# A hybrid decoder block on 8 cores: the state space moved into the attention's loop, and the three head groups joined block by block

## Chip, cores and metric

The kernel runs on 8 cores of one Trainium2 chip, the same program on each, two of the 16 sequences (2 x 2048 tokens) to a core, and no core talks to another. The metric is the device time of the slowest core in microseconds. A core has TensorE (PE in the profile, PEld its weight loads), VectorE (DVE), ScalarE (ACT), GpSimd (POOL), and SyncE (SP), which here only starts DMAs. Each engine works through its own instructions in order and waits on semaphores.

## What is computed

One decoder block: a norm, two token mixers side by side, a gated sum, and a feed-forward network with two more norms.

```
h = rmsnorm(x);  proj = h @ w_in            # q,k,v of 12 heads, u (512), two gates (2 x 1024)
q, k = partial_rope(q), partial_rope(k)
for each of 3 groups of 4 heads, (window, dilation) = (128,1), (512,4), (2048,16):
    tokens are regrouped by residue mod dilation; causal band of 128 keys;
    s = q k^T / 8;  m = max s;  p = exp(s - m);  l = sum p;  o = p v / l;  lse = m + log l
attn = sum over groups of softmax(lse) * o          # 4 heads x 64
x_t = a x_{t-1} + B u_t (complex, 64 states a group);  y = gelu(Re(C x) + d u)
ssm  = (y @ w_a) * sigmoid(y @ w_b)
x = x + (gate0 * (attn @ w_attn_out) + gate1 * ssm) @ w_out
x = x + (silu(h2 @ w_gate) * (h2 @ w_up)) @ w_down,  h2 = rmsnorm(x)
out = rmsnorm(x)
```

## The kernel before

For each of its two sequences q a core runs three stages, B, C and D; then one feed-forward stage takes all 32 token tiles. Each stage has one function for each engine (pe_b, act_b, dve_b, pool_b, sp_b and so on), and the order of the work is the order in which these functions write instructions: it is laid out by hand, with a semaphore for each handover. The functions *_all (L1504 to L1563) string the stages together.

**Stage B, attention.** 48 blocks of 128 queries, 16 to a group (`BLOCKS`, L30). All engines loop over the block number ix. TensorE's loop body (L634 to L653) is, for block ix: scores(ix), transp(ix+1), pt(ix-1), proj(ix+3), pv(ix-1): the projection of q, k, v (16 matmuls, L566 and L570) runs three blocks ahead, the products with v one behind. A block whose n is above 0 has a previous block's keys too, so 256 columns a head, else 128. ACT evacuates the projection (L668 to L675), takes the exponentials of four heads (L685, `Exp` with the negative maximum as bias) and copies the block's result (L697). DVE copies transposed q, k (L735), takes maxima of two score banks (L750) and negates them in one operation (L754), and copies the transposed probabilities (L762, L764). GpSimd turns q and k (rope, L865 to L869). Results of groups 0 and 1 are stored by SP to the DRAM buffer `att` (L908) with their maxima; for each block of group 2 SP loads the two matching pieces (L920), and DVE joins the three: `differ` and `combine` (L768 to L809), twelve dependent small operations, after ACT's `weights` (L543). TensorE transposes the result (L537) and ACT copies it into `attn_fm` (L551); the last four of these run inside stage C.

In sequence 0, stage B also norms the 16 token tiles (act_a, dve_a, pe_a: L481 to L511) and sets up the state space: powers of a and the input matrices ahead of the loop (`dve_setup_powers`, which from L312 waits for `s_bc_in`, the tables loaded at L249 to L252), then for each of 8 octets of channels a product on DVE (Q_AT), one on GpSimd, transposes and small matmuls on TensorE, copies on ACT, and stores of the matrices to DRAM. Tables of block numbers (Q_AT to TOUT_AT, L457 to L465) say in which block each step is written: from block 9 on, three blocks to an octet.

**Stage C, state space.** pe_c projects u in 16 steps of 8 matmuls through two alternating banks (L990), transposes it (L1000), and goes through the 8 octets: `gs` (L1014), then `yout` (L1029 to L1034), and after every second one transposes (L1045). ACT copies the projections (L1065) and applies Gelu (L1071). DVE copies (L1078), multiplies (L1088, L1090), adds (L1103), scans (L1112), multiplies twice (L1119), and copies the output (L1095). SP loads 1280 KB of matrices and 512 KB of tables for each octet from DRAM into three buffers (sp_c, L955).

**Stage D, gates and output.** 4 token blocks of 512: for each of 8 channel chunks two gates, the attention's output and the two halves of the state space's (L1181 to L1205), then the output projection (L1220 to L1228) and the residual (L1286). Weights come on GpSimd's queue (load_dp, L1141; L1138). SP loads the residual tile tt+3 once tile tt is written (`if tt >= 1 and tt + 3 < 16: load(tt + 3)`, L1165). Of the next stage the first norm tiles are written between (HOOKS, LATER). In the D of sequence 0, GpSimd starts the two later q, k, v weights of sequence 1 once TensorE has finished the last gate product (L1526 to L1528).

**Feed-forward.** Blocks of 512 tokens through 22 chunks (L1478, L1483; ACT's Silu L1419; DVE L1456), then the down projection (L1499). Before its first product DVE waits for the landing of every store to `x1buf`, as its result tile `actb` lies where the residual tiles lay (L1445).

PSUM has eight banks; stage B uses all of them, and stage C others than those that the tail of B still needs. SBUF is laid out by hand: `at(name, kb, ...)` puts each tile at a fixed place, and stages reuse each other's places.

Of the kernel before, what the change touches and what calls it, by code (L numbers as in the profile page):

```python
# [50 lines left out]
def build_program():  # L51
# [31 lines left out]
    with ExitStack() as top:  # L83
# [31 lines left out]
        def at(name, kb, cols, dt=BF16):  # L115
# [15 lines left out]
        wqs = [at(f"wg{i}", kb, 8 * 768) for i, kb in enumerate((92, 0, 12))]  # L131
        W3s = [w_[:].rearrange("p (k c) -> p k c", k=8) for w_ in wqs]
        vaug = [at(f"vaug{i}", 24 + 0.53125 * i, 260) for i in range(6)]
        qktm = [at(f"qktm{i}", 27.25 + i, 512) for i in range(3)]
        qkT = [at(f"qkT{i}", 30.25 + i, 512) for i in range(3)]
        prob = [at(f"prob{i}", 33.25 + 2 * i, 1024) for i in range(2)]
        probT = [at(f"probT{i}", 37.25 + 2 * i, 1024) for i in range(2)]
        ob = [at(f"ob{i}", 41.25 + 1.0625 * i, 264, F32) for i in range(4)]
        q8 = [at(f"q8{i}", 45.5 + 0.5 * i, 128, F32) for i in range(3)]
        rp = [[at(f"rp{i}_{k}", 47 + 0.5 * (2 * i + k), 128, F32) for k in range(2)] for i in range(3)]  # L140
        smask = at("smask", 50, 512)
        ag = [at(f"ag{i}", 51 + 3.125 * i, 3 * 264, F32) for i in range(4)]
        prod = at("prod", 63.5, 768, F32)
        attm = [at(f"attm{i}", 66.5 + 0.5 * i, 256) for i in range(2)]
        nb = [at(f"nb{i}", 67.5 + 0.0625 * i, 4, F32) for i in range(2)]
        cm = at("cm", 67.625, 4, F32)
        cd = [at(f"cd{i}", 67.6875 + 0.0625 * i, 12, F32) for i in range(2)]
        cl = at("cl", 67.8125, 12, F32)
        cden = at("cden", 67.875, 4, F32)
# [15 lines left out]
        KB = at("KB", 129.25, 256)  # L165
        mrow = at("mrow", 138, 128, F32)
        s_ds = at("s_ds", 138.5, 128, F32)
        E = at("E", 68, 4 * NJ * 16, F32)
        te = at("te", 72.25, 4 * NJ * 16, F32)
        Qb = at("Qb", 63.5, 1024)  # L170
        MO = [at(f"MO{i}", kb, 2560) for i, kb in enumerate((187, 78))]
# [4 lines left out]
        wus = at("wus", 70, 8 * 512)  # L176
        Y = at("Y", 0, 8192)
        U = at("U", 16, 8192)
        P1 = [at(f"P1{i}", 32 + i, 512) for i in range(2)]
        P2 = [at(f"P2{i}", 34 + i, 512) for i in range(2)]  # L180
        tab = [[at(f"tab{j}{k}", 36 + 4 * j + 2 * k, 512, F32) for k in range(2)] for j in range(3)]
        m1 = [at(f"m1{i}", 48 + 2 * i, 512, F32) for i in range(2)]
        m2 = [at(f"m2{i}", 52 + 2 * i, 512, F32) for i in range(2)]
        zz = [at(f"zz{i}", 56 + 2 * i, 512, F32) for i in range(2)]
        mats = [at(f"mats{i}", kb, MAT_W) for i, kb in enumerate((60, 78, 88))]


        dpw = [at(f"dpw{i}", kb, 26 * 256) for i, kb in enumerate((104, 117, 0, 13))]
# [12 lines left out]
                for i, kb in enumerate((130, 104, 117, 0, 13, 139, 147, 155, 163, 171, 179))]  # L201
# [40 lines left out]
        def sp_setup_in(e):  # L242
            for dst, src in ((lam[:], s_lam), (cst[:], c_cst), (jv[:], c_jv)):
                e.dma_start(out=dst, in_=src).then_inc(sg["s_par_in"], 16)
            e.dma_start(out=identb[:], in_=c_ident).then_inc(sg["ident_in"], 16)
            e.dma_start(out=gain0[:], in_=gains[0:1, :].partition_broadcast(128)).then_inc(sg["ident_in"], 16)

# [136 lines left out]
        def pe_mats_turn(e, o):  # L384
            e.wait_ge(sg["s_q"], o + 1)
            if o == 0:
                e.wait_ge(sg["a_evac"], 16)
            else:
                e.wait_ge(sg["s_kact"], o)
                e.wait_ge(sg["s_kdve"], o)  # L390
# [1282 lines left out]
```

## Time and profile before

| | |
|---|---|
| median of 3 runs | 2407.64 us (2403.0 to 2408.46) |
| the profiled execution | 2408.11 us; its slowest core spans 2406.6 us |
| spans of the 8 cores | 2380.3 to 2406.6 us |
| mean granted TensorE clock of the slowest core | 0.940 |
| busy: PE, DVE, ACT, POOL | 85%, 42%, 36%, 10% of the span |

On the slowest core the stages of sequence 0 begin at 57 us (first transposes), 420 (C) and 544.5 (D), those of sequence 1 at 826, 1082 and 1201.5; the feed-forward network begins at 1461.7. All times are counted from the span's start. In the stretches below the columns after the length are PE, PEld, DVE, ACT and POOL in this order, then the clock that the throttle granted to TensorE as a share of 2.4 GHz, the share of the 16 DMA engines that was busy, and what they moved. A group of instructions shows its count, the busy time of all, the mean of one in ns, and the idle time of its engine just before with what ended it.

### The profile page before, as it was taken

What the parts mean: (1) busy time and instruction counts of PE and PEld (TensorE: products, weight loads), DVE (VectorE), ACT (ScalarE), POOL (GpSimd) and SP (SyncE); (2) the same over time, 40 slices, a digit from 0 to 9 for tenths busy, and PEclk for the clock granted to TensorE, in tenths of its full rate; (3) what the DMA queues carried; (4) which work ended last, traced back from release to release, by engine and by line L of the source; (5) the groups of instructions that cost most, each with busy time, mean ns of one, the idle gap of its engine ahead of it and who ended that gap; (6) DMA issues with size and microseconds to landing.
All of it is one profiled execution on the core that took longest, in us unless ns stands there. A gap on an engine that the chain in (4) does not pass through costs nothing.

```text
span 2406.6 us, 36434 instructions; the slowest of 8 cores (2380.3 to 2406.6 us)
## 1 busy us (share of the span) xinstructions
PE 2046.2 (85%) x12040; PEld 1065.8 (44%) x12040; DVE 1013.1 (42%) x1802; ACT 864.7 (36%) x1746; POOL 246.6 (10%) x484
## 2 busy tenths in 40 slices
PE   0777676759999599867599995999999999999998
PEld 0454343444444266635444442444444444444443
DVE  2576557354555255673544541223232323232322
ACT  2556545212454266652122521323232323232321
POOL 0244632000000133310000002000000000000000
PEclk9998888869999799978699998999999999999999
DMA  8312245438223701113472269420211111111101
GB/s 177 91 55 92 75 133 107 124 140 170 89 96 114 178 30 51 49 42 124 144 176 70 89 120 205 84 88 27 79 36 70 44 62 53 53 61 45 62 27 53
DMA packets 77525, 215.71 MB, mean 90 GB/s; under 512 B 15008, under 2 KB 36512, under 8 KB 71072
## 3 DMA queue, kind: packets, MB, share of 16 engines
q1 hardware_dynamic: 70000, 166.72, 20.8%
q0 software_dynamic: 7344, 46.66, 11.3%
q8 instruction: 103, 1.69, 0.3%
q14 instruction: 78, 0.64, 0.1%
HBM read 205.75 MB, written 57.39 MB: 109 GB/s over the span
## 4 chain that ended last, share of the span: by engine, by line
PE 70%; DVE 9%; DMA 6%; issue 5%; ACT 4%; SPq 3%; POOL 1%; DVEq 1%; ACTq 0%; POOLq 0%
PE bank L1499 13%; PE bank L1483 13%; PE bank L1478 12%; PE bank L1181 5%; PE bank L566 4%; PE bank L1186 4%; PE bank L1228 3%; PE bank L1205 2%; PE bank L1200 2%; PE bank L570 2%; PE bank L990 2%; SPq L450 1%; DVE ob L750 1%; PE bank L1195 1%; PE bank L591 1%
## 5 line engine op out<-in xcount | busy, mean ns | idle before, releaser
L1478 PE MATMUL bank<-h2fm,wgu 128*128 128x512 bf16 x1408 | 334.0, 380 | 14.8 <-DVE xres L1286 14.8
L1483 PE MATMUL bank<-h2fm,wgu 128*128 128x512 bf16 x1408 | 333.9, 380 | 10.5 <-DVE actb L1456 10.5
L1499 PE MATMUL bank<-wd,actb 128*128 128x512 bf16 x1408 | 308.6, 379 | 0.0
L1456 DVE TENSOR_TENSOR actb<-silu,bank 128x512 bf16<-128x512 f32 x176 | 120.9, 688 | 439.5 <-PE bank L1483 409.8
L1419 ACT ACTIVATE silu<-bank 128x512 f32<-128x512 f32 x176 | 105.1, 597 | 419.1 <-PE bank L1478 405.7
L1478 PEld LDWEIGHTS bank<-h2fm,wgu 128*128 128x128 bf16 x1408 | 137.9, 98 | 182.2 <-issue 16.9
L1483 PEld LDWEIGHTS bank<-h2fm,wgu 128*128 128x128 bf16 x1408 | 138.0, 98 | 177.9 <-issue 12.9
L566 PE MATMUL bank<-wg,h_fm 128*128 128x512 bf16 x768 | 205.0, 415 | 3.6 <-ACT qktm L670 2.3
L1499 PEld LDWEIGHTS bank<-wd,actb 128*128 128x128 bf16 x1408 | 136.6, 98 | 159.5
L685 ACT ACTIVATE prob<-bank,nb 128x256 bf16<-128x256 f32 (+1 forms) x384 | 133.0, 432 | 146.8 <-DVE nb L754 146.2
L750 DVE TENSOR_REDUCE ob<-bank 128x2 f32<-128x512 f32 (+1 forms) x128 | 77.1, 644 | 142.4 <-PE bank L600 139.8
L1181 PE MATMUL bank<-h_fm,dpw 128*128 128x512 bf16 x512 | 123.5, 385 | 1.0 <-ACT sA L1245 1.0
L566 PEld LDWEIGHTS bank<-wg,h_fm 128*128 128x128 bf16 x768 | 88.6, 124 | 78.8 <-issue 29.9
L1186 PE MATMUL bank<-h_fm,dpw 128*128 128x512 bf16 x512 | 121.1, 379 | 0.0
L1344 ACT ACTIVATE junkf<-xr 128x1024 bf16<-128x1024 f32 x32 | 33.8, 1056 | 225.9 <-DVE xr L1437 225.9
L505 PE MATMUL bank<-identb,htm 128*128 128x128 bf16 x256 | 21.6, 233 | 96.2 <-DVE htm L495 70.3
L570 PE MATMUL bank<-wg,h_fm 128*128 128x256 bf16 x768 | 102.9, 278 | 0.0
L1437 DVE TENSOR_TENSOR xr<-bank,xr 128x512 f32<-128x512 f32 x64 | 44.2, 690 | 136.8 <-PE bank L1499 136.8
L1228 PE MATMUL bank<-wos,mrg 128*128 128x512 bf16 x384 | 91.9, 402 | 10.0 <-DVE xres L1286 10.0
L570 PEld LDWEIGHTS bank<-wg,h_fm 128*128 128x128 bf16 x768 | 85.5, 120 | 26.4 <-issue 5.8
L865 POOL TENSOR_TENSOR rp<-q,ropec 128x128 f32<-128x128 f32 x96 | 52.9, 551 | 345.1 <-ACT qktm L670 345.1
L1268 DVE TENSOR_TENSOR sE<-sE,bank 128x512 f32<-128x512 f32 x64 | 44.0, 688 | 93.1 <-ACT sE L1249 93.1
(195 smaller groups left out, 2839.1 us busy)
## 6 DMA issues: line engine op xcount, KB each, us to landing
mats<-ssm_mats SPq DMA_DIRECT2D x16, 1280.0 KB, 6.6
xst<-x SPq DMA_DIRECT2D x32, 512.0 KB, 6.2
xres<-x SPq DMA_DIRECT2D x32, 512.0 KB, 5.7
x1buf<-xres SPq DMA_DIRECT2D x32, 512.0 KB, 3.8
xf<-x1buf SPq DMA_DIRECT2D x32, 512.0 KB, 3.9
xr<-x1buf SPq DMA_DIRECT2D x32, 512.0 KB, 3.4
out<-xr SPq DMA_DIRECT2D x32, 512.0 KB, 2.6
dpw<-wdp POOLq DMA_DIRECT2D x8, 1664.0 KB, 17.9
```

The costliest lines, as they stand in the source:

```text
L566: e.matmul(bQK[:, :], lhsT=hblk[:, kc, :], rhs=W3[:, kc, 0:512], start=kc == 0, stop=kc == 7)
L570: ins = e.matmul(bV[:, 0:256], lhsT=hblk[:, kc, :], rhs=W3[:, kc, 512:768], start=kc == 0, stop=kc == 7)
L685: ins = e.activation(out=prob[ix % 2][:, h * 256:(h + 1) * 256][:, cols], in_=bS2[h % 2][:, (h // 2) * 256:(h // 2 + 1) * 256][:, cols], f ...
L750: ins = e.tensor_reduce(out=mx[:, par, :], in_=bS2[par][:, :].rearrange("p (j k) -> p j k", j=2)[:, :, lo:256], axis=mybir.AxisListType.X, ...
L1181: ins = e.matmul(bG0[:, :], lhsT=W[:, kc, cs], rhs=H3[:, kc, tsl], start=kc == 0, stop=kc == 7)
L1186: ins = e.matmul(bG1[:, :], lhsT=W[:, 8 + kc, cs], rhs=H3[:, kc, tsl], start=kc == 0, stop=kc == 7)
L1228: ins = e.matmul(bO[half][:, :], lhsT=MG3[:, kc, i * 128:(i + 1) * 128], rhs=WO3[:, kc, half * 512:(half + 1) * 512], start=kc == 0, stop= ...
L1419: e.activation(out=silu[m % 2][:], in_=banks[m % 2][:, :], func=AF.Silu).then_inc(sg["f_silu"], 1)
L1456: e.tensor_tensor(out=AC3[:, c, :], in0=silu[m % 2][:], in1=banks[2 + m % 2][:, :], op=ALU.mult).then_inc(sg["f_act"], 1)
L1478: ins = e.matmul(banks[m % 2][:, :], lhsT=W[:, kc, cs], rhs=H2[:, kc, :], start=kc == 0, stop=kc == 7)
L1483: ins = e.matmul(banks[2 + m % 2][:, :], lhsT=W[:, 8 + kc, cs], rhs=H2[:, kc, :], start=kc == 0, stop=kc == 7)
L1499: ins = e.matmul(bF[k % 3][:, :], lhsT=AC3[:, c, i * 128:(i + 1) * 128], rhs=WDF[c][:, half * 512:(half + 1) * 512], start=c == 0, stop=c ...
```

## The change

The state space has no stage of its own any more. Its steps are written into the attention's loop at half-block times t = 2 ix and 2 ix + 1: TensorE calls `pe_c(2*ix)` after transp and `pe_c(2*ix+1)` after proj, ACT `act_c(2*ix)` after its exponentials and `act_c(2*ix+1)` at the end of its body, DVE `dve_c(2*ix)` ahead of ptcopy and `dve_c(2*ix+1)` at the end. A step that TensorE writes at t is taken up by ACT and DVE at t+1, the scan at t+2. Tables give the times, the first entry for sequence 0, the second for sequence 1:

```diff
+        U_AT = [{32 + i: i for i in range(16)}, {8 + i: i for i in range(16)}]
+        UT_AT = [{48 + 2 * o: o for o in range(8)}, {24 + o: o for o in range(8)}]
+            def half_of(j):
+                return 66 + (8 * j) // 5 if q_ == 0 else 32 + 2 * j
...
+        def c_bank(q, i):
+            return bC[1] if q == 0 else bC[i % 2]
+        def pe_c(e, q, t):
+            if t in U_AT[q]:
+                i = U_AT[q][t]
...
+                if q == 0 and i >= 1:
+                    e.wait_ge(sg["c_u"], q * 16 + i)
+                if q == 1 and i >= 2:
+                    e.wait_ge(sg["c_u"], q * 16 + i - 1)
+                for kc in range(8):
+                    ins = e.matmul(c_bank(q, i)[:, :], lhsT=HS[:, kc, i, :], rhs=WU3[:, kc, :], start=kc == 0, stop=kc == 7)
```

So the 20 steps of matrices and outputs (8 gs, 8 yout, 4 transposes) stand in blocks 33 to 48 of sequence 0 and one to a block in 16 to 35 of sequence 1. They share two banks, bC (bank 6, which the setup uses in sequence 0 before, and bank 7), so a step waits for what DVE and ACT read of the one before:

```diff
+                if o == 0:
+                    e.wait_ge(sg["c_ucopy"], q * 8 + 8)
...
+                elif o == 1:
+                    e.wait_ge(sg["c_m"], 2 * n)
+                elif o % 2 == 0:
+                    e.wait_ge(sg["c_gelu"], 2 * (n - 1))
+                else:
+                    e.wait_ge(sg["c_ycopyD"], q * 4 + (o - 3) // 2 + 1)
+                    e.wait_ge(sg["c_ycopyA"], q * 4 + (o - 3) // 2 + 1)
```

Half of the output copies go from DVE to ACT. Matrices are loaded into two buffers instead of three (gs and output parts apart), in sequence 0 the first two octets by SP at block 30 (`sp_c_first`), in sequence 1 at the start.

**Groups joined as they come.** Blocks of groups 1 and 2 load the running state (sums, weights, negative maximum) that the group before left in `att`, four blocks ahead, after all stores that it rests on have landed. GpSimd multiplies it by its weight, DVE adds the block's own products; group 2 then divides. `differ`, `combine` and `weights` go, and ACT copies a block's result (o_copy) only in group 0.

```diff
+            def carry(ix):
...
+                e.tensor_tensor(out=dm[p][:], in0=ob[ix % 4][:, 260:264], in1=st[ix % 4][:, 260:264], op=ALU.subtract).then_inc(sg["b_dm"], 1)
+                e.wait_ge(sg["b_w"], k + 1)
...
+                e.tensor_tensor(out=heads(opr[p][:, 0:260]), in0=heads(st[ix % 4][:, 0:260]),
+                                in1=wst[p][:].unsqueeze(2).to_broadcast([128, 4, 65]), op=ALU.mult).then_inc(sg["b_mult"], 1)
...
+            def fold(ix):
...
+                e.tensor_tensor(out=ob[ix % 4][:, 0:260], in0=bO65, in1=opr[ix % 2][:, 0:260], op=ALU.add).then_inc(sg["b_fold"], 1)
...
+                k = ix + 4
+                if G1 <= k < NBLK:
+                    gi, dil, r_, n_, blk = BLOCKS[k]
+                    for j in range(4):
+                        e.wait_ge(sg[f"ob{j}_out"], 16 * (8 * q + (n_ + 1 if gi == 1 else 4 + r_ % 4 + 1)))
+                    if k >= G1 + 4:
+                        e.wait_ge(sg["b_mult"], q * 32 + k - G1 - 3)
+                    e.dma_start(out=st[k % 4][:], in_=att_rows(q, gi - 1, k)).then_inc(sg[f"st{k % 4}_in"], 16)
```

**Bank by bank.** Scores, maxima and exponentials of a block are handed over for each of the two score banks by itself (heads 0 and 2, heads 1 and 3), the maxima with one small operation each instead of one for both. The value projection and the transposed q, k share one bank now, with a wait each.

```diff
-                e.wait_ge(sg["b_negmax"], n + 1)
...
-                for h in range(4):
-                    ins = e.activation(out=prob[ix % 2][:, h * 256:(h + 1) * 256][:, cols], in_=bS2[h % 2][:, (h // 2) * 256:(h // 2 + 1) * 256][:, cols],
-                                       func=AF.Exp, scale=0.125, bias=nb[ix % 2][:, h:h + 1])
-                ins.then_inc(sg["b_exp"], 1)
+                for par in range(2):
+                    e.wait_ge(sg["b_negmax"], 2 * n + 1 + par)
+                    for h in (par, par + 2):
+                        ins = e.activation(out=prob[ix % 2][:, h * 256:(h + 1) * 256][:, cols], in_=bS2[par][:, (h // 2) * 256:(h // 2 + 1) * 256][:, cols],
+                                           func=AF.Exp, scale=0.125, bias=ob[ix % 4][:, 260 + h:261 + h])
+                    ins.then_inc(sg["b_exp"], 1)
```

**Setup and loads.** The norm tiles' loads go ahead of the state-space tables; the part of `dve_setup_powers` from L312 on (`dve_setup_b`) comes after the first five norm tiles; the setup's steps start at block 3 instead of 9 (`Q_AT = {3 + 3 * o + k: ...}`). TensorE writes the norm transposes and the setup after scores and transp instead of before. Only the weights of group 0 are loaded at the start; group 2's go into the same buffer at block 14, and at the change of sequence one such load stands ahead of x instead of two. dpw, wus and wos move with the memory map.

**Ends of the stages.** In stage D the residual tile tt+4 is loaded with tt+3 at the last tile of a token block, and in the feed-forward stage DVE waits for the stores at chunk 12:

```diff
-                    if tt >= 1 and tt + 3 < 16:
+                    if i >= 1 and tt + 3 < 16:
                         load(tt + 3)
+                    if i == 3 and tt + 4 < 16:
+                        load(tt + 4)
...
-            for k in range(4):
-                e.wait_ge(sg[f"d_x1{k}_out"], 16 * NSEQ * 4)
...
+                    if c == 12 and blk == 0:
+                        for k in range(3):
+                            e.wait_ge(sg[f"d_x1{k}_out"], 16 * NSEQ * 4)
```

## Rows read from the trace of the kernel before

**Rows 1.** Stretches; busy us (instructions) of each engine, granted clock, DMA share, GB/s:
```profile
0.00:82.00 82.00, 18.54 (x107) 10.39 (x108) 23.23 (x49) 19.63 (x42) 7.64 (x25) 0.98 0.67 155
82.00:420.00 338.00, 236.33 (x2132) 151.58 (x2131) 223.77 (x431) 192.69 (x483) 141.02 (x209) 0.88 0.35 91
420.00:544.50 124.50, 76.49 (x520) 55.17 (x519) 56.95 (x114) 24.62 (x39) 0.21 (x4) 0.76 0.41 137
826.00:1082.00 256.00, 218.28 (x1989) 143.30 (x1989) 143.35 (x377) 143.16 (x410) 73.97 (x199) 0.93 0.21 53
1082.00:1201.50 119.50, 77.46 (x521) 56.02 (x522) 56.75 (x111) 24.59 (x39) 0.21 (x4) 0.79 0.39 129
1447.00:1482.40 35.40, 10.18 (x40) 4.18 (x41) 2.11 (x4) 2.52 (x4) 12.13 (x23) 0.70 1.03 204
```

**Rows 2.** The operation at L754 in six stretches: one for each block:
```profile
81.80:184.50 102.70, 9.17 (x16) 0.98 0.22 65
184.50:249.50 65.00, 5.28 (x8) 0.82 0.31 93
249.50:320.50 71.00, 6.35 (x9) 0.86 0.34 105
320.50:419.00 98.50, 4.26 (x15) 0.83 0.51 107
843.00:988.10 145.10, 5.84 (x32) 1.00 0.13 38
1006.20:1075.30 69.10, 2.05 (x11) 0.85 0.16 44
```

**Rows 3.** Transfers on the chain that ended last: start us, us, what:
```profile
35.45 14.76 DMA s_ds<-s_d
...
406.77 20.59 DMA ag<-att
...
789.92 19.64 DMA xst<-x
...
1437.33 22.57 DMA xres<-x
1461.42 19.92 DMA x1buf<-xres
```

**Rows 4.** Groups by line: engine, operation, out<-in, count | busy us, mean ns | idle before:
```profile
L685 ACT ACTIVATE prob<-bank,nb 128x256 bf16<-128x256 f32 (+1 forms) x384 | 133.0, 432 | 146.8 <-DVE nb L754 146.2
...
L750 DVE TENSOR_REDUCE ob<-bank 128x2 f32<-128x512 f32 (+1 forms) x128 | 77.1, 644 | 142.4 <-PE bank L600 139.8 <-DMA att<-ob 2.6
...
L990 PE MATMUL bank<-wus,h_fm 128*128 128x512 bf16 x256 | 61.0, 397 | 2.6 <-ACT ag L697 1.4 <-ACT Y L1065 0.9
L670 ACT ACTIVATE qktm<-bank 128x512 bf16<-128x512 f32 x96 | 57.3, 597 | 0.0
...
L865 POOL TENSOR_TENSOR rp<-q,ropec 128x128 f32<-128x128 f32 x96 | 52.9, 551 | 345.1 <-ACT qktm L670 345.1
...
L1112 DVE TENSOR_TENSOR_SCAN zz<-r,m 128x128 f32<-128x128 f32 x64 | 21.8, 405 | 0.3 <-DVE m L1103 0.3
...
L1119 DVE TENSOR_TENSOR P<-zz,tab 128x508 bf16<-128x508 f32 x32 | 20.6, 684 | 2.6 <-DVE zz L1112 2.4
...
L805 DVE TENSOR_TENSOR prod<-prod 128x256 f32<-128x256 f32 x32 | 14.1, 440 | 3.3
...
L1071 ACT ACT_TABLE_LOAD x2 | 2.6, 1283 | 41.0 <-PE bank L1034 41.0
```

**Rows 5.** DMA issues: count, KB each, median us to landing:
```profile
mats<-ssm_mats SPq DMA_DIRECT2D x16, 1280.0 KB, 6.6
...
att<-ob SPq DMA_DIRECT2D x64, 132.0 KB, 1.8
ag<-att SPq DMA_DIRECT2D x64, 132.0 KB, 2.4
```

**Rows 6.** Waits of the DMA queue SP: us in total, times, longest us:
```profile
SPq L907 <- ACT ob L697: 305.3, 54, 28.6
```

More of the change, by code:

```diff
@@ L427, in dve_mats_k @@
                 e.wait_ge(sg["s_kpad_out"], 64 * o)
[L428 removed]
+            e.tensor_tensor(out=KB[:, 0:16], in0=banks[6][:, 0:16], in1=s_ds[:, o * 16:(o + 1) * 16], op=ALU.add).then_inc(sg["s_kdve"], 1)
         def sp_mats_out(e, o):
@@ new lines, in sp_c_gs @@
+        def sp_c_gs(e, q, o):
+            n = q * 8 + o
+            if q == 0 and o == 0:
+                e.wait_ge(sg["s_toep_out"], 8 * 256)
+                e.wait_ge(sg["s_mats_out"], 8 * 64)
+                e.wait_ge(sg["s_kpad_out"], 8 * 64)
+                e.wait_ge(sg["s_tab_out"], 64)
+                e.wait_ge(sg["s_e"], 8)
+                e.wait_ge(sg["s_q"], 8)
+                e.wait_ge(sg["s_mtr"], 8)
+            if o >= 2:
+                e.wait_ge(sg["c_gs"], 2 * (n - 1))
+            e.dma_start(out=matg[o % 2][:], in_=ssm_mats[o][:, 0:MAT_M3]).then_inc(sg[f"matg{o % 2}_in"], 16)
+            if o >= 2:
+                e.wait_ge(sg["c_p"], 2 * (n - 1))
+            for k in range(2):
+                e.dma_start(out=tab[o % 2][k][:], in_=ssm_tab[k, :, o * 512:(o + 1) * 512]).then_inc(sg[f"tabs{o % 2}_in"], 16)
@@ new lines, in sp_c_y, with sp_c, sp_c_first @@
+        def sp_c_y(e, q, o):
+            if o >= 2:
+                e.wait_ge(sg["c_y"], 2 * (q * 8 + o - 1))
+            e.dma_start(out=maty[o % 2][:], in_=ssm_mats[o][:, MAT_M3:MAT_W]).then_inc(sg[f"maty{o % 2}_in"], 16)
+        def sp_c(e, q, ix):
+            if ix in MG_AT[q]:
+                sp_c_gs(e, q, MG_AT[q][ix])
+            if ix in MY_AT[q]:
+                sp_c_y(e, q, MY_AT[q][ix])
+        def sp_c_first(e, q):
+            e.wait_ge(sg["a_normed"], 16 * (q + 1))
+            for o in range(2):
+                sp_c_gs(e, q, o)
+                sp_c_y(e, q, o)
@@ L723, in act_b @@
                         act_tables(e, TFUNC_AT[ix])
-            o_copy(NBLK - 1)
-            weights(e, q, NBLK - 3)
+                act_c(e, q, 2 * ix + 1)
+            attn_copy(NBLK - 4)
+            act_c(e, q, T_TAIL)
+            act_c(e, q, T_TAIL + 1)
+            attn_copy(NBLK - 3)
+            attn_copy(NBLK - 2)
+            act_c(e, q, T_TAIL + 2)
+            attn_copy(NBLK - 1)
+            for t in range(T_TAIL + 3, T_END):
+                act_c(e, q, t)
         def dve_b(e, q):
@@ L1444, in dve_ffn @@
             e.wait_ge(sg["d_mrg"], 64)
-            for k in range(4):
-                e.wait_ge(sg[f"d_x1{k}_out"], 16 * NSEQ * 4)
             for blk in range(NB):
```

839 lines of the change are left out of this document (422 added, 417 removed).

## The prediction

> **What bounds the kernel now.** I read the stages first, then the pace of the attention blocks, then the chain of waits. [rows 1] cut the part up to the feed-forward network. Two stages have every engine half idle: the state space of each sequence, 124.5 and 119.5 us, in which TensorE is busy 76 and 77 us at a granted clock of 0.76 and 0.79 (a mean of its two levels, 1.2 and 2.4 GHz, with idle time between the matmuls), and DVE 57 us. They form a serial loop: matrices, products, scan, output matrices, Gelu. The attention of sequence 0 takes 338 us from the first maximum at 82, TensorE busy 236; that of sequence 1 takes 256, busy 218. Busy time by clock gives what TensorE has to do at full clock (an estimate): 236 x 0.88 + 76 x 0.76 = 266 us for sequence 0 and 218 x 0.93 + 77 x 0.79 = 264 for sequence 1.
>
> [rows 2] count one small DVE operation for each block, so a window's length by its count is the pace. Sequence 1 runs its first 32 blocks at 145.1/32 = 4.53 us at clock 1.00: TensorE is the bound. Its last blocks, with less TensorE work, take 69.1/11 = 6.28: there DVE joins three groups in some ten dependent operations a block, and bounds. Sequence 0, with norm tiles and state-space setup between, runs at 6.4 (blocks 0 to 15), 8.1 (16 to 23), 7.9 (24 to 32) and 6.6 us.
>
> [rows 3] are transfers on the chain of waits: 14.8 us for setup tables ahead of the first norm tile; 20.6 for the partial results at the end of attention 0; 19.6 for x behind two weight loads at the change of sequence; 22.6 for the last residual tile, issued after a flood of weights, and 19.9 for the store behind it.
>
> **The change, part by part.** The profiled execution took 2408.1 us (span 2406.6); the sum is made against it, and the median shown, 2407.6, is the same within 0.2%, about what a measurement of this kernel tells from no change.
>
> *Start.* The state-space tables' DVE part (seven operations of 0.7 us, some 5.5 with handovers) and its wait of 14.8 go behind the first five norm tiles, and only one weight load of three leaves first. Blocks 0 to 2 are projected meanwhile, which hides the moved operations. -20 us; bounds 0 (x is then what is late) and -25.
>
> *Sequence 0, blocks 0 to 15: +13.* Setup starts at block 3 instead of 9, on top of the norm tiles. DVE gets about 1.5 us a block of it; the maxima cost one more small operation and one more handover (two reductions of 0.64 each, now each followed by its own). Every third block TensorE waits for ACT's copies of the setup, some 2.7 us (an estimate). I take 7.3 us for 13 blocks, between the 6.4 with tiles alone and the 8.1 with setup and tables: 103 becomes 116; bounds 103 and 125.
>
> *Blocks 16 to 23: +55.* Two projections of u a block, through one PSUM bank. A projection is 61.0/32 = 1.9 us [rows 4], so TensorE needs 4.6 + 3.8 = 8.4. But the first waits for a copy that stands behind this block's exponentials in ACT's queue: reduction 0.64, four exponentials of 0.43, copy 0.6 (as ACT's evacuation of the same size) and smaller ones, about 3.3 past TensorE's own next work. The second stands behind the block's three evacuations, the longest 0.60, and setup copies: 2.5. That is 14.2 a block, 114 in all, plus a 6 us table step: 120 against 65. Bounds: 67 (all waits hide) and 140. This moves 33 us of projections out of the old stage.
>
> *Blocks 24 to 32: -21.* Setup ends at block 26; the transposes of u add about half a microsecond on TensorE and DVE. 5.5 us each is 50 for 71; bounds 41 and 71.
>
> *Blocks 33 to the state space's end: -76.* Old: 98.5 + 124.5, some 224 us. The three-group join goes: a carry on GpSimd, one small ACT exponential, one DVE addition of 260 columns (nearest row 0.44) and, in group 2, a division of the same width. GpSimd shows nothing of this shape; its product of 128 columns takes 0.55 mean, so 260 columns cost 0.5 to 1.1, off the path unless GpSimd's queue is late. I take 0.8. In come 20 state-space steps in 15 blocks: scan (21.8/16 = 1.4) and two products (0.7 each) ahead of the block's own copy, three more of 0.7 after it. TensorE at full clock: 4.1 a block and 23 for the steps, 87. On top go in-order waits: four of about 4.9 where a matrix step needs a Gelu that ACT runs after this block's exponentials, one 4.5 for a scan, three of 2.4 for copies, 5 us of scans: 128 with smaller ones (estimates from the order of each queue and the durations above). 12 us more because weights, 3.6 MB, are issued at block 30 ahead of the partial results of block 35 (here such a load took 20.6 us [rows 3], against 2.4 [rows 5]), and 8 of tail. 148; bounds 105 and 200.
>
> *Change of sequence: -10.* One weight load of 1.5 MB instead of two ahead of x halves the 19.6; bounds -4 and -15.
>
> *Sequence 1 with its state space: -67.* From the first maximum at 843 to the end, 358 us. Blocks 0 to 3: 14. Blocks 4 to 11, two projections over two banks, no such wait: 8.1 each, 65. Blocks 12 to 15, two transposes each: 5.7, 23. Blocks 16 to 35 with one step each: seven at 5.7, one at 8.6, eight with scan and output step at 7.8 (scan on the loop 2.9, Gelu with table loads 1.3 before and after it [rows 4]), four at 5.7: 130 less 1. Blocks 36 to 47: 4.45, as reductions, division, copies and TensorE's turn follow each other: 53. Tail 6. 291. Bounds 264 (TensorE's whole work) and 325.
>
> *Into the feed-forward network: -25.* The residual tile 15 is loaded with tile 14, 50 us earlier, so no weight flood is before it; DVE waits for the stores only at chunk 12, where they have landed. In [rows 1] TensorE does 10.2 us of work in 35.4 there. Bounds -20 and -27.
>
> Moved at no cost: the queue SP carries as many loads of partial results as before (one a block in groups 1 and 2 for two in group 2) and eight matrix loads a sequence more; it waited 305 us for ACT's results [rows 6], and matrices are asked for two steps ahead of use. If that cover goes, each load costs its 6.6 us [rows 5]. Stage D and the feed-forward network keep their own work.
>
> Sum: -20 + 13 + 55 - 21 - 76 - 10 - 67 - 25 = -151; 2408 - 151 = **2257 us**.
>
> **A rule against it.** In the old stage Gelu needs two table loads in all, 1283 ns each, beside Exp [rows 4]; now 16 output steps stand between exponentials, so 32 loads, 41 us of ACT. The forecast takes about 30 of these 41 and the Gelus' 19 as paid. The Trainium skill (ScalarE: Activation LUTs, "Table sets: the hidden batching unit") says to group activations by table set, which this change gives up, and puts a load at about 2.7 us. The trace's loads take 1283 ns, and the measured figure decides; by the page's, the loads alone would be 86 us, an estimate.
>
> **Rivals.**
> 1. TensorE is the bound everywhere. For: 266 and 264 us of work, and sequence 1's pace of 4.53. Against: in-order queues on ACT and DVE. Blocks 0 to 15 keep 103, the rest of sequence 0 runs as its remaining 190 us plus tail, 200; sequence 1 saves 30 more: 434 - 303 + 30, some 160 less: 2100.
> 2. ACT is the bound, as each Gelu and its two loads lie on the path: the other 30 us come on top, 2287. For: two loads of 1283 ns with an idle ACT in the old stage [rows 4]. Against: ACT was busy 143 of 256 us in attention 1 [rows 1]. This is what the rule of the Trainium skill (ScalarE: Activation LUTs) named above warns of.
> 3. Slower: the partial results' round trip through DRAM. SP stores block k-4, waits for the landing, loads for block k. It costs 1.8 + 2.4 us alone [rows 5], inside the slack of two blocks (9 us); behind matrices and weights it took 20.6. If all 64 carrying blocks came late, 151/64 = 2.4 us each is where it decides; at 4 us late each, 2257 + 256 = 2513. Against: SP's long waits for others [rows 6], and the flood is short.
> 4. The state space does not hide: each step lengthens its block by what it took before. Then only start, ends and the faster join remain: 20 + 35 + 31 blocks x 1.8 (6.28 less 4.45) - 13 = 98: 2310. Against: the idle halves above.
>
> **How the numbers follow.** Forecast 0.62 (its own range 2210 to 2310), rival 1 0.20, rival 2 0.09, rival 3 0.05, rival 4 0.04. The range leaves out rival 3 and half of rival 1: 2140 to 2340. Faster by over 0.2%: 0.94 (all but rival 3 and a remainder), within: 0.01, slower: 0.05.
>
> **What would show it.** Right: first maximum near 62; blocks 16 to 23 of sequence 0 the slowest, near 14 us, TensorE there waiting for ACT's copies; blocks 33 to 47 near 8.5; output gates of sequence 0 starting near 497, of sequence 1 some 310 us after the second sequence's first matmul; no wait for the residual tile ahead of the feed-forward network; about 16 loads each for Gelu and back to Exp. Wrong: TensorE over 90% busy in both attentions (rival 1); DVE's maxima waiting for partial results in most blocks (rival 3).

## The result and the profile after

Two runs took 2367.4 and 2371.8 us; two further ones, with all cores at a lower granted clock, are left out of the comparison. The ratio to the kernel before is 0.985 (95% interval 0.982 to 0.987): 37 us faster, where 151 were forecast, and outside the range 2140 to 2340. The profiled execution is the one of 2367.4 us; its slowest core spans 2365.8, 40.8 less than before.

First the stages of that core, in the columns of [rows 1]. The cuts are the first maximum, blocks 16, 24 and 33 of sequence 0, its first gate; then blocks 16 and 36 and the first gate of sequence 1; last the 35.4 us from the end of the output projection, the length of the last stretch of [rows 1].

```profile
core 4: us, PE busy (x) PEld busy (x) DVE busy (x) ACT busy (x) POOL busy (x), PEclk, DMA share, GB/s
0.00:66.20 66.20, 16.84 (x88) 9.39 (x88) 22.40 (x47) 18.69 (x41) 6.19 (x21) 0.90 0.69 168
66.20:181.80 115.60, 96.89 (x867) 60.65 (x866) 100.33 (x137) 69.66 (x182) 62.79 (x79) 0.91 0.30 81
181.80:330.70 148.90, 91.66 (x507) 48.67 (x508) 38.66 (x70) 53.06 (x102) 39.21 (x61) 0.77 0.30 84
330.70:400.30 69.60, 50.42 (x489) 35.48 (x488) 37.24 (x78) 29.03 (x81) 29.51 (x63) 0.92 0.48 116
400.30:559.10 158.80, 98.74 (x809) 71.50 (x810) 86.16 (x214) 79.09 (x159) 34.78 (x81) 0.80 0.45 126
951.70:1104.30 152.60, 127.20 (x1155) 89.94 (x1154) 102.00 (x221) 84.31 (x198) 48.04 (x122) 0.94 0.51 138
1104.30:1180.10 75.80, 54.65 (x391) 34.55 (x391) 37.07 (x113) 41.20 (x104) 26.70 (x66) 0.82 0.30 63
...
1427.50:1462.90 35.40, 34.26 (x159) 15.60 (x160) 6.88 (x10) 7.25 (x11) 12.13 (x23) 1.00 1.02 203
```

| stretch | before | forecast | after |
|---|---|---|---|
| to the first maximum | 81.8 | 62 | 66.2 |
| sequence 0, blocks 0 to 15 | 102.7 | 116 | 115.6 |
| blocks 16 to 23 | 65.0 | 120 | 148.9 |
| blocks 24 to 32 | 71.0 | 50 | 69.6 |
| block 33 to the first gate | 224 | 148 | 158.8 |
| first gate to the first projection of sequence 1 | 281.5 | 271.5 | 267.6 |
| sequence 1, first maximum to first gate | 358.5 | 291 | 339.0 |
| first gate of sequence 1 to the end | 1205.1 | 1180 | 1185.7 |

(In the kernel before a block is cut at its negation, 0.7 us behind its first maximum.) Three stretches carry the miss: 29 us in blocks 16 to 23, 30 in 24 to the first gate, 48 in sequence 1. The ends, the change of sequence and blocks 0 to 15 came near the forecast. The two sequences themselves, from first maximum to first gate, which were to get 96 us shorter, got 11 us longer together (+30 and -19.5): all that the change gained stands in the start, the change of sequence and the part behind the first gate of sequence 1. The cores differ: the first maximum stands at 56 to 58 us on four of them and at 66 to 71 on the other four (77 to 81 before).

Next the groups of instructions that answer to [rows 4]: count, busy time of all, mean ns of one, idle time of the engine just before and what ended it.

```profile
L608 PE MATMUL bank<-wus,h_fm 128*128 128x512 bf16 x256 | 78.1, 460 | 56.8 <-ACT Y L684 56.8
L642 PE MATMUL bank<-U,matg 128*128 128x128 bf16 x256 | 21.6, 252 | 56.9 <-ACT Y L692 23.0 <-DMA matg<-ssm_mats 22.5 <-ACT yact_fm L697 9.3
L959 ACT ACTIVATE attn_fm<-bank 128x256 bf16<-128x256 bf16 x32 | 40.4, 1262 | 21.6 <-PE bank L870 21.6
L939 ACT ACT_TABLE_LOAD x16 | 20.5, 1283 | 10.7 <-DVE ob L1028 10.5
L692 ACT ACT_TABLE_LOAD x15 | 19.2, 1283 | 0.3
L342 DVE TENSOR_TENSOR tang<-ph,mrow 128x2048 f32<-128x2048 f32 x2 | 5.0, 2519 | 16.4 <-DMA ssm_tab<-tkk 16.4
```

The projections of u (L608, L990 before) wait 56.8 us for ACT's copy of the one before and take 78.1 us for the 61.0 of [rows 4]. The matrix steps (L642) wait for Gelu, for a transfer and for copies. One DVE operation waits 16.4 us for the store of a table.

Block 21 of sequence 0 in order of time (start, length, engine and line), without TensorE's other lines:

```profile
282.62 0.59 ACT L684 ACTIVATE Y<-bank 128x512 bf16<-128x512 f32 x1
283.36 3.45 PE L608 MATMUL bank<-wus,h_fm 128*128 128x512 bf16 x8 [2.20 <-ACT Y L684]
286.86 1.89 PE L794 MATMUL bank<-wg,h_fm 128*128 128x512 bf16 x8
...
289.83 0.28 ACT L922 ACTIVATE q<-bank 128x128 f32<-128x128 f32 x1 [6.62 <-PE bank L799]
290.01 0.59 ACT L924 ACTIVATE qktm<-bank 128x512 bf16<-128x512 f32 x1
290.48 0.39 ACT L929 ACTIVATE vaug<-bank 128x256 bf16<-128x256 f32 x1
290.75 1.05 ACT L422 ACTIVATE MOa<-bank 128x1024 bf16<-128x1024 bf16 x1
291.65 0.63 ACT L423 ACTIVATE MOa<-bank 128x512 bf16<-128x512 bf16 x1
292.13 0.65 ACT L684 ACTIVATE Y<-bank 128x512 bf16<-128x512 f32 x1
292.92 3.29 PE L608 MATMUL bank<-wus,h_fm 128*128 128x512 bf16 x8 [3.29 <-ACT Y L684]
```

TensorE idles 2.20 and 3.29 us, 5.5 together where 3.3 and 2.5 were forecast. What was not forecast stands behind: the eight matmuls after these pauses take 3.45 and 3.29 us, those at L794, of the same size, 1.89. The granted clock tells them apart (here for the first of the two, for L794, and for the second projection of block 22, which follows a pause of 3.08 us):

```profile
283.36:286.81 3.45, 3.45 (x12) 1.47 (x13) 0.00 (x0) 0.00 (x0) 0.19 (x1) 0.54 0.55 169
286.86:288.75 1.89, 1.89 (x13) 1.07 (x11) 1.55 (x2) 0.00 (x0) 0.00 (x0) 1.00 0.00 0
312.03:313.95 1.92, 1.92 (x13) 1.29 (x14) 0.00 (x0) 0.00 (x0) 1.92 (x2) 1.00 0.00 0
```

So a pause was not followed by the low clock every time: of the 15 projections of these blocks that follow one, 11 took 3.2 to 3.6 us at 0.50 to 0.58, and four, behind pauses of 1.9, 1.9, 3.1 and 1.9 us, took 1.92 at 1.00. The granted clock of the whole stretch is 0.77.

SP's queue at the end of the setup (start, time in issue):

```profile
388.77 13.36 SPq L463 DMA_DIRECT2D ssm_mats<-kpad  x16
404.01 0.33 SPq L758 DMA_DIRECT2D matg<-ssm_mats  x1
...
409.27 0.71 SPq L767 DMA_DIRECT2D maty<-ssm_mats  x1
410.09 0.65 SPq L1201 DMA_DIRECT2D att<-ob  x1
421.20 2.17 SPq L1209 DMA_DIRECT2D st<-att  x4
```

and who waited in 380 to 432 us (total, times, longest):

```profile
PE bank L642 <- DMA matg<-ssm_mats: 22.5, 2, 19.8
...
DVE mx L1022 <- DMA st<-att: 14.5, 3, 11.8
```

Two transfers are late here, for different reasons. Sixteen Toeplitz stores hold SP for 13.4 us, then it waits for their landing, then come the matrices: TensorE's first matrix step waits 19.8 us for one that was issued only at 404.01. The running state that DVE waits 11.8 us for, that of block 33, was issued at 386.58, ahead of the stores; it took 13.5 us to land (median of these loads 3.0 in this kernel), while a gate weight of 1664 KB, issued by GpSimd at 385.71, took 14.2. The running states of blocks 35 to 38 stand behind stores and matrices (421.20); DVE waited 1.7 us for the first of them. Blocks 32 to 35 take 15.9, 18.9, 12.8 and 10.9 us, 58.5 together.

In group 2 of sequence 1 blocks took 5.7 us instead of 4.45. One turn of the loop:

```profile
1128.37 1.04 PE L799 MATMUL bank<-wg,h_fm 128*128 128x256 bf16 x8
...
1129.61 0.28 ACT L922 ACTIVATE q<-bank 128x128 f32<-128x128 f32 x1 [1.35 <-PE bank L799]
1129.78 0.59 ACT L924 ACTIVATE qktm<-bank 128x512 bf16<-128x512 f32 x1
1130.26 0.39 ACT L929 ACTIVATE vaug<-bank 128x256 bf16<-128x256 f32 x1
1130.52 1.28 ACT L959 ACTIVATE attn_fm<-bank 128x256 bf16<-128x256 bf16 x1
...
1131.95 0.38 PE L844 MATMUL bank<-identb,prob 128*128 128x128 bf16 x4 [0.76 <-ACT attn_fm L959]
```

The projection's end releases ACT's evacuations, behind which the copy of the attention output stands; the transposes of the probabilities (L844) share its bank and wait for it, and the next projection follows them.

### The profile page after: what moved, and what is told of

It reads as the page before. It is cut to its first block, busy times and chain, and to the rows that moved or that the text cites. A ratio compares the mean times of both kernels' runs of the same rounds, so it can differ in the third digit from the quotient of the medians.

```text
span 2365.8 us, 37413 instructions; the slowest of 8 cores (2341.8 to 2365.8 us)
## 1 busy us (share of the span) xinstructions
PE 2072.6 (88%) x12040; PEld 1076.0 (45%) x12040; DVE 977.8 (41%) x1698; ACT 896.3 (38%) x1749; POOL 296.0 (13%) x612
## 4 chain that ended last, share of the span: by engine, by line
PE 76%; ACT 7%; issue 5%; DMA 4%; DVE 4%; SPq 3%; POOL 0%; ACTq 0%; DVEq 0%; another core or an unknown queue 0%; POOLq 0%
PE bank L1612 13%; PE bank L1591 13%; PE bank L1596 13%; PE bank L794 6%; PE bank L1291 5%; PE bank L1296 4%; PE bank L1340 3%; PE bank L608 3%; PE bank L799 3%; PE bank L1317 2%; PE bank L1312 2%; SPq L463 2%; PE bank L844 1%; PE bank L1307 1%; DMA xst<-x 1%
## 5 line engine op out<-in xcount | busy, mean ns | idle before, releaser
L794 PE MATMUL bank<-wg,h_fm 128*128 128x512 bf16 x768 | 207.3, 418 | 2.2 <-ACT qktm L924 2.0
L939 ACT ACTIVATE prob<-bank,ob 128x256 bf16<-128x256 f32 (+1 forms) x384 | 140.8, 439 | 104.2 <-DVE ob L1028 70.1
L1022 DVE TENSOR_REDUCE mx<-bank 128x2 f32<-128x256 f32 (+1 forms) x192 | 109.5, 570 | 99.0 <-PE bank L831 75.3
L922 ACT ACTIVATE q<-bank 128x128 f32<-128x128 f32 x96 | 26.7, 278 | 272.5 <-PE bank L799 272.5
L608 PE MATMUL bank<-wus,h_fm 128*128 128x512 bf16 x256 | 78.1, 460 | 56.8 <-ACT Y L684 56.8
L794 PEld LDWEIGHTS bank<-wg,h_fm 128*128 128x128 bf16 x768 | 89.9, 125 | 78.4 <-issue 31.3
L1456 ACT ACTIVATE junkf<-xr 128x1024 bf16<-128x1024 f32 x32 | 33.8, 1057 | 226.8 <-DVE xr L1549 226.8
L799 PEld LDWEIGHTS bank<-wg,h_fm 128*128 128x128 bf16 x768 | 84.5, 120 | 33.1 <-issue 14.4
```

The costliest lines, as they stand in the source:

```text
L608: ins = e.matmul(c_bank(q, i)[:, :], lhsT=HS[:, kc, i, :], rhs=WU3[:, kc, :], start=kc == 0, stop=kc == 7)
L794: e.matmul(bQK[:, :], lhsT=hblk[:, kc, :], rhs=W3[:, kc, 0:512], start=kc == 0, stop=kc == 7)
L799: ins = e.matmul(bV, lhsT=hblk[:, kc, :], rhs=W3[:, kc, 512:768], start=kc == 0, stop=kc == 7)
L939: ins = e.activation(out=prob[ix % 2][:, h * 256:(h + 1) * 256][:, cols], in_=bS2[par][:, (h // 2) * 256:(h // 2 + 1) * 256][:, cols], fun ...
L1022: e.tensor_reduce(out=top_, in_=bS2[par][:, :].rearrange("p (j k) -> p j k", j=2)[:, :, lo:256], axis=mybir.AxisListType.X, op=ALU.max).th ...
```

## Experiments

The theory after reading the traces: the steps were placed as forecast, and the rest of the gain is held by the order of two queues, ACT's and SP's. The rival: the engines' own work on the handovers bounds these stages, and moving an instruction only moves the wait. A ratio is the time over that of the kernel before, run beside it; a stretch "in the middle" is the median of the eight cores of a profiled execution.

**u_copy_early.**

```diff
             for ix in range(NBLK):
+                if q == 0:
+                    act_c(e, q, 2 * ix, True)      # copy of U(2 ix - 1)
...
                 if ix >= G1:
                     weight(ix)
+                if q == 0:
+                    act_c(e, q, 2 * ix + 1, True)  # copy of U(2 ix)
```

> Changed kernel, but in sequence 0 ACT copies each projection of u as soon as TensorE can have it: the copy of the second projection of a block stands first in the next block's work, that of the first right behind the exponentials and the small weight exponential, ahead of the three evacuations and the setup's copies. Theory (TensorE waits twice a block for a copy that is late only by its place in ACT's queue, and the pause drops the clock for the projection that follows): blocks 16 to 23, 148.9 us in the changed kernel, fall to 85 to 100; the wait of the U projection (L608 there) for ACT's copy, 56.8 us before 32 projections, falls below 20; its mean matmul from 460 ns to 240 to 300; the whole kernel is 50 to 65 us faster than the changed one, about 2305 to 2320 us. Rival A (the setup's own handovers, or SP's queue of stores, bound these blocks, the copy only shows there): blocks 16 to 23 stay above 130, another wait takes the place. Rival B (the low clock has nothing to do with the pauses): the waits go but the mean stays above 400 ns; blocks 16 to 23 near 120.

Ratio 0.961 (0.959 to 0.963), 2313.7 us. Blocks 16 to 23 fell from 148.9 to 92.7 us, the wait from 56.8 to 13.8. On the profiled core, blocks 16 to 23 and 32 to 35:

```profile
184.10:276.80 92.70, 73.91 (x507) 45.38 (x508) 46.97 (x71) 54.35 (x104) 39.52 (x61) 0.91 0.46 131
328.30:387.20 58.90, 26.94 (x208) 19.20 (x208) 21.92 (x54) 11.58 (x34) 10.82 (x30) 0.71 0.78 200
```

The same 507 matmuls take 73.9 us of TensorE instead of 91.7, at a clock of 0.91 instead of 0.77: with the pauses most of the low clock went, so 18 of the 56 us lie in TensorE's own time and the rest in the waits. The mean matmul fell to 400 ns only, not to 240 to 300; that expectation was wrong in kind, as 379 ns is the shortest record of this line (the records of successive matmuls overlap: eight of them are 1.89 us of busy time). Block 16 stays at 24 us (DVE's wait for the table, 16.0). Blocks 32 to 35 take 58.9 us after 58.5: this fix does not touch them.

**queue_shift.**

```diff
-        TOEP_AT = at_iter(9, 3, 8)
+        TOEP_AT = at_iter(7, 3, 8)
...
-                    if ix == 30:
+                    if ix == 28:
                         sp_c_first(e, q)
...
-                if ix == 31:
+                if ix == (37, 20)[q]:
                     load_dp(e, 0)
-                if ix == 33:
+                if ix == (39, 37)[q]:
```

> Changed kernel with transfers moved in time only. Sequence 0: the stores of the Toeplitz parts of each octet and the load of the first two octets' matrices by SP two blocks earlier (blocks 7, 10, ... and 28 instead of 9, 12, ... and 30), and the two gate weight loads of GpSimd at blocks 37 and 39 instead of 31 and 33. Sequence 1: the two gate weight loads at blocks 20 and 37 instead of 31 and 33. Theory (blocks 32 to 36 stand still because the loads of the running state and of the matrices sit in SP's queue behind 16 stores that it takes 10 to 13 us to issue, and behind 3.6 MB of weights): sequence 0, block 32 to 36, 58.5 us in the changed kernel, falls by 20 to 30; sequence 1, block 34 to 35, 14.6 us, falls to 6 to 7; together the kernel is 25 to 38 us faster than the changed one. Rival (these blocks are slow by the order of the engines' own steps, the transfers only end near by): under 8 us in all; or the stores two blocks earlier hold up the running state of blocks 16 to 32, which then lose what the later ones gain.

Ratio 0.982 (0.980 to 0.983): a miss, some 7 us of the 25 to 38 expected, with intervals that overlap. The stop moved to block 32, 25.7 us; from block 24 to the first gate it is 228.3 us on the slowest core after 228.4, in the middle 223.4 after 228.6. Waits of that stretch, 375 to 402 us on core 1:

```profile
DVE mx L1022 <- DMA st<-att: 20.8, 1, 20.8
...
PE bank L642 <- DMA matg<-ssm_mats: 9.3, 1, 9.3
```

The lump of stores and matrices only stood earlier: here the next running state was issued at 391.2 us, right behind the matrices, and landed with the last of them, at 401.3. In sequence 1 block 34 took 8.4 us instead of 14.6, but block 35 took 9.3. That is no clear gain, as the cores of the changed kernel differ as much: block 34 takes 6.9 to 8.3 us on four of them, where the running state of block 35 left at most 0.2 us behind the second gate weight and landed in 2 to 5 us, and 13.3 to 15.3 on the other four, where it left 0.5 to 1.4 us behind the weight and took 11 to 13. Blocks 34 to 37 take 31.9 us in the middle, here 30.4.

**attn_bank.**

```diff
+        def at_bank(q, ix):
+            return bfv(bC[1])[:, 0:256] if q == 1 and ix >= 34 else bAT
...
-                if ix >= G2 + 3:
+                if ix >= G2 + 3 and not own(q, ix - 3):
                     e.wait_ge(sg["b_attn"], q * 16 + ix - G2 - 2)
```

> Changed kernel, but from block 34 of sequence 1 on the transposed attention output goes into a bank of its own (the state space's second, free by then), so that TensorE's transposes of the probabilities no longer wait for ACT's copy of that output. Theory (blocks 36 to 47 of sequence 1 run in a loop: projection, ACT's evacuations 1.3 us, its strided copy 1.3 us behind them, transposes, projection): their pace, 5.7 us a block, falls to 4.5 to 4.8, from block 36 to the first gate 76 us to 62 to 66; 10 to 14 us less for the kernel. Rival (the maxima and the join on DVE, or the granted clock, bound these blocks): pace stays above 5.4, under 4 us in all.

Ratio 0.982 (0.981 to 0.984). Blocks from 38 on run at 4.4 to 5.2 us, and from block 36 to the gate:

```profile
1112.70:1178.40 65.70, 50.01 (x391) 33.32 (x391) 37.16 (x113) 41.69 (x105) 26.90 (x66) 0.86 0.33 72
```

10 us less in that stage (in the middle 66.3 after 72.9), as the theory had it; of the whole some 6 us, with intervals that overlap.

**ends_alone.** The kernel before with the last diff of the section on the change, and nothing else of it.

> Kernel before, with one part of the change alone: residual tiles loaded one ahead at the end of a token block in stage D, and DVE's wait for the stores at chunk 12 of the feed-forward network instead of ahead of it. Theory (both transfers lay on the path by themselves): 18 to 25 us faster than before, 2382 to 2390. Rival (the ends gain only because stage D of the changed kernel starts from another state of queues and weights): under 8 us.

Ratio 0.990 (0.988 to 0.991), 2381.5 us for 2406.1: 24.5 us. The ends pay by themselves, as much as two thirds of what the whole change brought.

**queue_relief.** u_copy_early and attn_bank together, and:

```diff
-            for s_ in range(16):
+            for s_ in range((0, 6, 11)[part], (6, 11, 16)[part]):
...
-                    if ix == 30:
-                        sp_c_first(e, q)
+                    if ix in (29, 30):
+                        sp_c_gs(e, q, ix - 29)
+                    if ix in (31, 32):
+                        sp_c_y(e, q, ix - 31)
...
-        TAB_AT = {12: (0, 0), 13: (0, 1), 14: (0, 2), 16: (1, 0), 17: (1, 1), 18: (1, 2)}
+        TAB_AT = {12: (0, 0), 13: (0, 1), 14: (0, 2), 18: (1, 0), 19: (1, 1), 20: (1, 2)}
```

> The early copies of u and the bank for the attention output together, and on top transfers spread in sequence 0: the 16 Toeplitz stores of an octet written over three blocks instead of one, the matrices of the first two octets loaded in four pieces at blocks 29 to 32 that wait only for what they read (not for the landing of all stores of the setup), the two gate weight loads at blocks 38 and 42, and the second half of the block tables two blocks later, so that DVE finds its tile stored. Theory (SP's queue, in which running states stand behind 10 to 13 us of stores and a flood of 3.6 MB, holds blocks 32 to 36, and DVE's 16 us wait for the store of the tables holds block 16): from u_copy_early, core 7, blocks 32 to 36, 64.6 us, fall to 35 to 45; blocks 16 to 23, 92.7, to 78 to 86; with 7 us from the bank about 2265 to 2280 us. Rival (shifting the stores, as in queue_shift, only moves the stop to another block): blocks 32 to 36 and their neighbours gain under 10 us together, about 2295 to 2305 us.

Ratio 0.948 (0.945 to 0.951), 2286.5 us: the stages at the upper end of what was expected, the whole 6 us above it. (The 64.6 us that it starts from were of another stretch; blocks 32 to 35 took 58.9 there.) Blocks 16 to 23, then 32 to 35:

```profile
185.70:272.10 86.40, 71.32 (x505) 45.13 (x514) 48.34 (x70) 55.46 (x105) 43.62 (x61) 0.92 0.44 125
323.00:365.80 42.80, 26.60 (x208) 19.51 (x211) 22.09 (x55) 12.09 (x36) 9.78 (x28) 0.80 0.68 197
```

Spread out, the transfers leave blocks 32 to 35 at some 43 us instead of 58.5 in the changed kernel and 58.9 in u_copy_early. The stores in three parts, the matrices in four with fewer waits, and the later gate weights came in one run; which of them gave the 16 us isn't shown.

**no_gelu.** `func=AF.Gelu` in act_c becomes `AF.Copy`.

> Changed kernel with a plain copy in place of the state space's Gelu, on the same instructions: the 32 table loads for Gelu and back to Exp go, the output leaves Gelu out. Theory (about three quarters of the loads, 30 us of 41, lie on the path, as the prediction took it): 25 to 35 us faster than the changed kernel, 2335 to 2345; blocks 16 to 35 of sequence 1 from 152.5 to 137 to 142. Rival A (wholly on the path, and each load costs a drop of the clock too): over 45 us, under 2325. Rival B (hidden beside TensorE): under 10 us, above 2360.

Ratio 0.976 (0.969 to 0.984), 2345.7 us: by the medians 24 us less, just under the theory's range, by the ratios 20, with intervals that overlap. Two table loads are left at the exponentials of 31 around Gelu and Exp, so 29 went, 37 us of ACT. Blocks 16 to 35 of sequence 1:

```profile
946.30:1084.50 138.20, 119.03 (x1155) 86.60 (x1154) 101.59 (x220) 63.85 (x182) 47.87 (x122) 0.99 0.58 153
```

138.2 us for 152.6; in the middle 136.7 for 152.8, and from block 33 to the first gate of sequence 0 148.0 for 163.3. So the stages show the price more clearly than the whole, some 31 us, near the forecast's 30: most of the loads, not all, lie on the path. The Trainium skill (ScalarE: Activation LUTs, "Table sets: the hidden batching unit") tells to group activations by table set and puts a load at about 2.7 us. Leaving the group cost time here too; but the trace's loads take 1283 ns each, and ACT sat idle for 0.3 us in all before the 15 ahead of Gelu (L692 above).

**best.** queue_relief with sequence 1's weight loads at blocks 20 and 37.

> queue_relief, and in sequence 1 the two gate weight loads at blocks 20 and 37 instead of 31 and 33. Theory (there block 34 stands still since the store of block 31 takes 8 us to land behind the first load, and the running states of blocks 35 to 38 stand behind it in SP's queue): blocks 34 to 37 of sequence 1, 32 us in queue_relief, core 6, fall to 25 to 27; 4 to 7 us less than queue_relief, about 2275 to 2283. Rival (queue_shift had the same loads moved and its blocks 34 to 37 still took 30 us, since a drop of the clock takes the place of the transfer): under 2 us.

Ratio 0.950 (0.949 to 0.952), 2288.1 us: no gain. Blocks 34 to 37 fell by 1.6 us only. The stop in block 34 did go (6.9 to 8.4 us on all cores, where six of queue_relief's took 13.5 to 15.5), but blocks 35 to 37 took it back on most, at granted clocks of 0.78 to 0.82, as the rival had it. And blocks 41 to 43 rose from 17.6 to 24.8 (in the middle from 14.4 to 18.9): the moved load, issued at 1036.1 us, is still in flight when the two that follow it leave at 1040.9 and 1041.5, and DVE waits 7.2 us for a running state.

**best_gelu.** The kernel best with:

```diff
-            if t - 1 in YO_AT[q]:
+            if t - 1 in YO_AT[q] and ((q == 0 and t % 2 == 0 and t < T_TAIL) == early):
```

> The kernel of the run best, and in sequence 0 ACT runs the Gelu of octets 0, 2, 4 and 6 ahead of the next block's exponentials instead of behind them. Theory (the prediction's four waits of about 4.9 us, where the next matrix step needs a Gelu that stands behind exponentials, are paid in blocks 35, 39, 43 and 47): TensorE's wait of the matrix step for ACT's Gelu, 18.6 us in 5 times in queue_relief, core 6, falls below 8; the part from block 33 to the first gate gets 6 to 12 us shorter. Rival (the exponentials, now 3.8 us later behind two Gelus and two table loads, hold the block instead): no shorter, or longer by up to 8 us.

Ratio 0.943 (0.941 to 0.944), 2271.8 us. TensorE's matrix step waits for Gelu, in best:

```profile
PE bank L642 <- ACT Y L694: 20.7, 6, 6.1
```

and in best_gelu:

```profile
PE bank L642 <- ACT Y L694: 7.4, 5, 1.9
```

From block 33 to the first gate it takes 142.1 us on the slowest core and 132 to 136 on the others, against 153 to 161: in the middle 18 less, more than expected.

**spread_steps.** In half_of, `32 + 2 * j` for sequence 1 becomes `32 + 3 * j`.

> The kernel of the run best_gelu without the bank for the attention output and with the weight loads of sequence 1 back at their place; and in sequence 1 the 20 state-space steps written at every third half block, from block 16 to 46, instead of one to a block from 16 to 35 (the two later gate weight loads then wait until after the loop). Theory (a step adds about 2.2 us to whichever block it stands in, for it goes through the queues of ACT and DVE in order: blocks with one take 6.5 to 7.2 us, blocks without 4.5 to 5.7): from block 16 of sequence 1 to its first gate 228 us in the changed kernel, 222 to 232 here. Rival (the last blocks, in which TensorE works 55 of 76 us, hide steps that the full blocks of group 1 pay): 205 to 216.

Ratio 0.940 (0.939 to 0.942), 2261.4 us. From block 16 of sequence 1 to its gate it takes 217 to 221 us on all cores, against 219 to 229 in the changed kernel (in the middle 218.2 for 226.8): 8.6 less, between the two expectations. The late blocks seem to hide a part of the steps, but most of a step's cost goes with it wherever it stands; two of the gate weights are loaded later here as well, and what that gave isn't separated.

**final.** queue_relief and the early Gelus.

> queue_relief with the Gelus of sequence 0 ahead of the exponentials, the weight loads of sequence 1 at their old place (blocks 31 and 33). Theory (moving those loads bought nothing, as the run best showed): within 6 us of best_gelu's 2272. Rival (the drop of the clock that took their place in best is spared): 2255 to 2264.

Ratio 0.940 (0.938 to 0.941), 2260.1 us: 12 us under best_gelu, 8 by the ratios. The theory that those loads are indifferent fell: moving them cost time, in blocks 41 to 43 half of it (in the middle 20.6 us in best_gelu, 14.4 here). The rival's number came, but its clock does not account for it: in best_gelu these blocks have a granted clock of 1.00 on the four cores where they take 16.8 to 18.1 us, and on the four where they take 23 to 25 (clock 0.82 to 0.89) DVE waits 6.8 to 7.5 us for a running state while gate weights are in flight.

The two sequences now take 389.1 and 328.4 us in the middle, from first maximum to first gate, after 459.4 and 356.4 before: 98 us less, where 96 were forecast. That they agree is luck: 70 of them come in sequence 0, where 29 were forecast, and 28 in sequence 1, where 67 were, and the kernel has four fixes that the forecast didn't know.

## Why the prediction was wrong

The direction was right, but by the ends alone. The main step, that the state space hides in the attention's loop, failed in the kernel as it was: the two sequences were to get 96 us shorter and got 11 longer. The sum failed in three steps.

*Blocks 16 to 23 (+55, measured +84).* The forecast's two waits a block came: 13 of 15 lasted 1.9 to 3.4 us, 2.6 on average, for 3.3 and 2.5; the two others, 12.7 and 10.5, stand in blocks 16 and 19, at the two table steps; in block 16 DVE waits 16 us for the store of a table. All TensorE's idle time is 57 us, for 46 of waits and 6 of table step. The mis-sized term is TensorE's own work: 8.4 us a block, 67 in all, were put down, and it was busy 91.7. Eleven projections behind a pause took 3.2 to 3.6 us for 1.9 at the low clock, 18 us that u_copy_early took back (73.9). And the step took a wait as given that a place in ACT's queue made: u_copy_early took 56 us off.

*Blocks 24 to the first gate (-97, measured -67).* The 12 us for late partial results did come, 11.8 at the end of block 32, but beside GpSimd's gate weight and not behind the matrices. What was put at nothing is SP's queue, listed under "moved at no cost": sixteen issues of 10 to 13 us together for each octet and a wait for their landing stand ahead of the first matrices, and TensorE waits 19.8 us for these. Shifting the lump moved the stop, spreading it (with the gate weights later) gave back 16 us in blocks 32 to 35. Blocks 24 to 28, forecast at 5.5 each, took 37.2 us on the slowest core, 10 more; no run looks into that. The waits for Gelu in this step were priced rightly: "four of about 4.9", and ordering them away gave 18 us (in the middle 153.0 in best, 134.9 in best_gelu). One sum of this step is off too: 15 blocks at 4.1 and 23 for the steps make 85, not 87.

*Sequence 1 (-67, measured -20 in that stretch).* Four parts. Blocks 36 to the gate, 59 forecast, took 75.8: the forecast let reductions, division and copies follow each other and did not see the loop through ACT's copy; attn_bank shows 10 of these 17 us. Blocks 16 to 35, 130 forecast, took 152.6: steps without Gelu were put at 5.7 us, and blocks with any step take 6.5 to 7.3 at full clock, where TensorE is busy 5.6 to 6.5; block 34 took 14.6, as on this core and three others the next running state left just behind a gate weight. Blocks 0 to 3 were put at 14 us and took 19. And the sum was short: the terms given for blocks 16 to 35 make 134, not 130. Why a step adds about 2 us also at full clock isn't settled: spread_steps excludes neither the queues nor TensorE's own work.

*Rivals.* The first gate of sequence 0 came at 559, not at 497, and TensorE was busy 62 to 84% of the stages of sequence 0, so rival 1 fell. Rival 2 isn't borne out: without 29 of the table loads the stages got 31 us shorter, about what the forecast had counted for all of them. Rival 3 came at a few places only: over the 64 blocks that carry them DVE waited 22 us for partial results in all. Rival 4, that each step lengthens its block by what it took before, had the mechanism of sequence 1 nearly right: blocks 4 to 35 take 244.0 us after 145.4, so 99 of the 119.5 us of the old stage came back as longer blocks, where the forecast's terms make 73.

*As forecast or near it:* blocks 0 to 15 (116, measured 115.6), start (-20, measured -15), change of sequence (-10, -13.9), the feed-forward network (-25, -19.4 after the first gate; alone 24.5), blocks 4 to 11 of sequence 1 (65, 66). The range failed since the three steps missed to the same side: each engine-order wait that was not seen adds, none offsets another.

## What to carry to other kernels

When work is written into another loop, go through every in-order queue that it shares and ask of each copy which engine waits for it: here moving two copies within ACT's queue was worth 56 us, more than the whole change. Price a pause of TensorE with the slower matmuls that may follow it, and a burst of small stores with the loads queued behind it on the same DMA queue; spread such a burst, since shifting it only moved the stop here. And ask what else is in flight when a small load must land: a gate weight beside it made 3 us into 13.

## What the runs showed of the hardware

- Eight matmuls of 128x512 took 3.2 to 3.6 us behind 11 of 15 pauses of 1.9 to 12.7 us, at a granted clock of 0.50 to 0.58, and 1.92 behind the other four (1.9 to 3.1 us), at 1.00; the granted clock of the stretch rose from 0.77 to 0.91 when most of the pauses went.
- Sixteen stores of 16 to 32 KB from DRAM to DRAM occupied SP's queue for 10 to 13 us, though each landed in 2.2 to 2.4 us (medians of the kernel's 128).
- A load of 132 KB that took 3.0 us to land in the median took 13.5 when it was issued 0.9 us behind a weight load of 1664 KB (14.2). In sequence 1 the same load took 2 to 5 us where it left at most 0.2 us behind such a weight, and 11 to 13 where it left 0.5 to 1.4 us behind it.
- A copy of 128x256 that writes its columns 16 elements apart (L959) took ACT 1262 ns; one of 128x256 that writes them in runs of 64 (L929) took 0.39 us. No run changes this alone.
